# The sample tile's matmuls with 512 weight columns as two halves of 256

## The chip, the cores and the metric

One Trainium2 chip, and of it one core. The metric is the time on the device, in microseconds: 2453.55 us before the change, the median of three runs (2452.96 to 2453.56).

## The reference, cut to what matters

A two-layer encoder takes one step over 640 tokens of width 2048: 512 prompt tokens (four tiles of 128) and 128 sample tokens (8 streams of 16, one tile). A layer multiplies by three large weight matrices:

```
z    = rmsnorm(h, g_mix) @ w_in             # 2048 x 6144: u | gp | q | k | v | gr
y    = pool_mix(u) * silu(gp)               # trailing means, a map for each group
o    = groupnorm(retention(q, k, v, S0)) * silu(gr)
h    = h + concat(y, o) @ w_out             # 2048 x 2048
gate = sigmoid(rmsnorm(h, g_ple) @ w_pg)    # 2048 x 2048
h    = h + gate * (p_i @ w_ple)
```

All is float32. The change touches only how `h @ w_in`, `mix @ w_out` and `h @ w_pg` are computed for the sample tokens.

## The kernel before, in words

**Numbers in two parts.** Each float32 operand of the large products is split into a high and a low part of the type float32r, and a product x w is made of three matmuls: high by high, high by low, low by high. The parts of the activations are `Ahi` and `Alo` (128 x 16 x 640: 16 blocks of 128 input features, 640 tokens), written once for each normalized input. The parts of the weights are `Whi` and `Wlo`, two buffers of 2 x 512 columns each, filled anew all the time: SyncE loads a piece into `raw`, ScalarE rounds it to `Whi` (L511) and VectorE writes the rest to `Wlo` (L891).

**Streams.** The weight columns are taken in 40 groups of 512 (20 for each layer: `KINDS`, twelve of w_in named uq, kv and gt four times over, four of w_out, four of w_pg). `stream(q)` runs one group: it goes through the 16 blocks of the contraction (`s`, in pairs) and, for each, through the five token tiles. `tile(s, t)` issues the three matmuls of one block and one tile into bank `acc[:, t]` of PSUM, where a group's sum grows over the 16 blocks. `jobs(s)` puts small work (transposes, scores, the retention's updates) into the `side` and `osb` banks between tiles, at places written out by hand; so the order of all of TensorE's work is fixed in the code.

**Which operand stands still.** A matmul has a stationary operand of 128 x 128, loaded by a weight load of its own, and a moving one of up to 512 columns. In the streams of the kinds uq, gt, out and pg (`flipped`, 32 of the 40) the four prompt tiles keep 128 weight columns still and move 512 tokens (the branch `flipped and t < NPT`). The sample tile (t = NPT = 4) has only 128 tokens, so it keeps the tokens still and moves the 512 weight columns (the `else` branch), as all five tiles of the eight kv streams do. Such a tile is three matmuls: `Ahi` still with `Whi` moving, `Ahi` still with `Wlo` moving, `Alo` still with `Whi` moving.

**Signals.** The last matmul of the sample tile in a pair of blocks counts `w_used` (the weight buffer is free), the last of a prompt tile counts `acc_ready` (a bank may be emptied). In the profile a matmul is the helper's line L1441, a prompt tile's are named acc<-Ahi,Whi, acc<-Ahi,Wlo and acc<-Alo,Whi, and those of sample tiles and of the kv streams acc<-Whi,Ahi, acc<-Wlo,Ahi and acc<-Whi,Alo. In 8 blocks of the last stream the weight parts lie in the buffers Ahi and Alo, and the names are acc<-Ahi, acc<-Alo,Ahi and acc<-Ahi,Alo. Weight loads are listed as PEld, under the names of their matmul. A matmul whose operands are plain float32 leaves two records of each kind in the trace.

Of the kernel before, what the change touches and what calls it, by code (L numbers as in the profile page):

```python
# [10 lines left out]
P = 128  # L11
# [8 lines left out]
DH = 256  # L20
# [26 lines left out]
def order_of(q):  # L47
    n = q % G_LAYER
    return K_PG if n == 0 or n >= Q_PG else K_OUT if n >= Q_OUT else K_PLAIN
# [48 lines left out]
def freed(*key):  # L98
    return UNIT[key] + 3
# [36 lines left out]
def build(nc, a):  # L136
    with ExitStack() as ctx:
        def sb(name, shape, dt=F32):
            return ctx.enter_context(nc.sbuf_tensor(name, shape, dt))
# [6 lines left out]
        def psum(name, shape):  # L146
            return ctx.enter_context(nc.psum_tensor(name, shape, F32))
# [6 lines left out]
        Ahi = sb("Ahi", [P, KT, TOK], F32R)  # L154
        Alo = sb("Alo", [P, KT, TOK], F32R)
# [55 lines left out]
        acc = psum("acc", [P, NT, NW])  # L211
# [6 lines left out]
        def w_parts(m):  # L218


            p = m % PAIRS
            if m // PAIRS == DEPTH * G_LAYER - 1 and 2 <= p < PAIRS - 2:
                k = K_PG[2 * p - 4]
                return Ahi[:, k:k + 2, 0:NP], Alo[:, k:k + 2, 0:NP]
            return Whi[:, p % 2], Wlo[:, p % 2]
# [1207 lines left out]
        def _(pe):  # L1433
# [6 lines left out]
            def mm(out, lhsT, rhs, start=True, stop=True):  # L1440
                return nc.tensor.matmul(out, lhsT, rhs, start=start, stop=stop)  # L1441

            def stream(q, jobs=lambda s: None, first_of=None, tail=lambda s: None):


                ks, flipped = order_of(q), KINDS[q % G_LAYER] != "kv"

                def tile(s, t):
                    k = ks[s]
                    p, kk = divmod(s, 2)  # L1450
                    if s == 0 and q:
                        e, n = EMPTIED[q - 1, t]
                        pe.wait_ge(acc_out[e], n)
                    if q == 0 and s == 0:
                        pe.wait_ge(a_lo, 1)
                    elif first_of and t == 0:
                        pe.wait_ge(a_lo, (first_of[0] * 3 + first_of[1]) * KT + s + 1)
                    if first_of and first_of != (0, 0) and t == NPT and s % 4 == 0:
                        pe.wait_ge(side_free, freed("s", *first_of, s // 4))
                    last_q = q == DEPTH * G_LAYER - 1  # L1460
                    hi, lo = (part[:, kk] for part in w_parts(q * PAIRS + p))
                    first, last = s == 0, s == KT - 1
                    if flipped and t < NPT:
                        cols = slice(t * P, (t + 1) * P)
                        mm(acc[:, t], hi[:, cols], Ahi[:, k, 0:NP], first, False)
                        mm(acc[:, t], lo[:, cols], Ahi[:, k, 0:NP], False, False)
                        done = mm(acc[:, t], hi[:, cols], Alo[:, k, 0:NP], False, last)
                    else:
                        tok = slice(t * P, (t + 1) * P)
                        mm(acc[:, t], Ahi[:, k, tok], hi, first, False)  # L1470
                        mm(acc[:, t], Ahi[:, k, tok], lo, False, False)
                        done = mm(acc[:, t], Alo[:, k, tok], hi, False, last)
                    if last and (t < NPT or last_q):
                        done.then_inc(acc_ready, 1)
                    elif kk == 1 and t == (NPT - 1 if last_q and s >= 4 else NPT):

                        done.then_inc(w_used, 1)

                if q == DEPTH * G_LAYER - 1:
                    for s in range(KT - 4):  # L1480
                        if s % 2 == 0:
                            pe.wait_ge(w_lo, q * PAIRS + (s // 2 + 3))
                        for t in range(NT if s < 4 else NPT):
                            tile(s, t)
                        jobs(s)
                    pe.wait_ge(w_lo, q * PAIRS + PAIRS + 2)
                    for t in range(NPT):
                        for s in range(KT - 4, KT):
                            tile(s, t)
                    for s in range(4, KT):  # L1490
                        tile(s, NPT)
                        tail(s)
                    return
                if q == 0:

                    pe.wait_ge(first_w, 1)
                    pe.wait_ge(a_hi, 1)
                    for n, (w, x) in enumerate(((Whi, Ahi), (Wlo, Ahi), (Whi, Alo))):
                        if n:
                            pe.wait_ge(first_lo, n)  # L1500
                        for t in range(NPT):
                            mm(acc[:, t], w[:, 0, 0, t * P:(t + 1) * P], x[:, 0, 0:NP], n == 0, False)
                    for s in range(4):
                        if s == 1 or s == 2:
                            pe.wait_ge(w_lo, s // 2 + 3)
                        for t in range(0 if s else NPT, NT):
                            tile(s, t)
                        jobs(s)
                for s in range(0 if q else 4, KT - 2, 2):

                    pe.wait_ge(w_lo, q * PAIRS + (s // 2 + 3))
                    for t in range(NT):
                        tile(s, t)
                        tile(s + 1, t)
                        if t == 1:
                            jobs(s)
                    jobs(s + 1)
                pe.wait_ge(w_lo, q * PAIRS + PAIRS + 2)
                tile(KT - 2, 0)
                tile(KT - 1, 0)  # L1520
                jobs(KT - 2)
                tile(KT - 2, 1)
                tile(KT - 1, 1)
                jobs(KT - 1)
                for t in range(2, NT):
                    tile(KT - 2, t)
                    tile(KT - 1, t)
# [415 lines left out]
```

## Time and profile before

| what | us |
|---|---|
| median of three runs | 2453.55 |
| span of the profiled execution, first to last instruction | 2451.6 |
| the profiled execution's own time beyond the span | not listed by the page |
| TensorE matmul busy (PE) | 2441.2, 11192 instructions |
| TensorE weight load busy (PEld) | 2014.5, 11192 instructions |
| VectorE busy (DVE) | 1034.9 |
| ScalarE busy (ACT) | 640.3 |
| GpSimd busy (POOL) | 217.0 |

The span is divided into busy time of each engine. Matmuls are pipelined: one is listed with its start and with an end that is modelled, so two neighbours overlap in the listing, and the distance from start to start is what one costs in a row of them. Weight loads run beside matmuls. The granted clock of TensorE is 1.00 where it runs at 2.4 GHz and 0.50 at 1.2 GHz.

### The profile page before, as it was taken

The numbers are of one execution on the slowest core, as the hardware profiler recorded it, in microseconds if no ns is written. First come the engines' busy times: TensorE is split into PE (matmuls) and PEld (weight loads), VectorE is DVE, ScalarE is ACT, GpSimd is POOL, SyncE is SP. The second block draws the span as 40 slices with busy tenths as digits, with TensorE's granted clock in tenths as the row PEclk, the third lists the DMA queues.
The fourth block names the chain that finished last, engine by engine and source line by source line (L and its number), as shares of the span: only waits on it lengthen the run. The fifth ranks groups of instructions, "written<-read, shape, count | busy, mean of one in ns | idle before, by whom it ended". The sixth has DMA issues, their size and how long they took to land.

```text
span 2451.6 us, 27283 instructions
## 1 busy us (share of the span) xinstructions
PE 2441.2 (100%) x11192; PEld 2014.5 (82%) x11192; DVE 1034.9 (42%) x1591; ACT 640.3 (26%) x1004; POOL 217.0 (9%) x328
## 2 busy tenths in 40 slices
PE   9999999999999999999999999999999999999998
PEld 8888888888888888888888888888888888888887
DVE  6343443443455234444543434434434542344445
ACT  6212211221233213322432122122122232233223
POOL 2101101101101000000020110110110100000000
PEclk9999999999999999999999999999999999999999
DMA  7343243243243333223242432432432443322323
GB/s 231 100 122 118 81 129 119 80 130 118 80 122 123 99 99 108 74 78 112 81 151 79 138 112 78 131 119 79 125 117 87 117 127 116 112 78 78 95 69 112
DMA packets 181004, 264.84 MB, mean 108 GB/s; under 512 B 16816, under 2 KB 128752, under 8 KB 179600
## 3 DMA queue, kind: packets, MB, share of 16 engines
q1 hardware_dynamic: 143904, 173.05, 23.0%
q0 software_dynamic: 22976, 76.22, 9.5%
q10 hardware_dynamic: 14000, 13.83, 2.4%
q8 instruction: 88, 1.44, 0.2%
q14 instruction: 36, 0.29, 0.0%
HBM read 226.02 MB, written 37.02 MB: 107 GB/s over the span
## 4 chain that ended last, share of the span: by engine, by line
PE 98%; DVE 1%; DMA 1%; ACT 0%; issue 0%; SPq 0%; POOL 0%; DVEq 0%; POOLq 0%; ACTq 0%
PE acc L1441 88%; PE side L1441 8%; PE osb L1690 1%; DMA Z<-in_x_t 1%; PE side L1536 0%; PE side L1653 0%; PE side L1593 0%; PE osb L1441 0%; DVE Z L1294 0%; DVE HT L1287 0%; DVE Alo L894 0%; PE side L1626 0%; ACT Ahi L532 0%; DVE Ss L1316 0%; ACT qT L833 0%
## 5 line engine op out<-in xcount | busy, mean ns | idle before, releaser
L1441 PE MATMUL acc<-Ahi,Whi 128*128 128x512 f32 x2016 | 797.1, 396 | 0.4 <-DVE Wlo L891 0.4
L1441 PE MATMUL acc<-Alo,Whi 128*128 128x512 f32 x2016 | 785.2, 390 | 0.0
L1441 PE MATMUL acc<-Ahi,Wlo 128*128 128x512 f32 x2016 | 784.7, 389 | 0.0
L511 ACT ACTIVATE Whi<-raw 128x1024 fp32r<-128x1024 f32 x315 | 334.1, 1061 | 1461.2 <-PE acc L1441 1447.7
L891 DVE TENSOR_TENSOR Wlo<-raw,Whi 128x1024 fp32r<-128x1024 f32 x315 | 384.8, 1222 | 742.6 <-ACT Whi L511 742.3
L1441 PE MATMUL acc<-Whi,Ahi 128*128 128x512 f32 x1144 | 448.3, 392 | 0.0
L1441 PE MATMUL acc<-Whi,Alo 128*128 128x512 f32 x1144 | 445.6, 389 | 0.0
L1441 PEld LDWEIGHTS acc<-Ahi,Whi 128*128 128x128 f32 x2016 | 378.6, 188 | 81.0 <-issue 3.4
L1441 PE MATMUL acc<-Wlo,Ahi 128*128 128x512 f32 x1144 | 445.1, 389 | 0.0
L1441 PEld LDWEIGHTS acc<-Alo,Whi 128*128 128x128 f32 x2016 | 378.5, 188 | 80.4
L1441 PEld LDWEIGHTS acc<-Ahi,Wlo 128*128 128x128 f32 x2016 | 378.9, 188 | 77.8 <-issue 1.0
L1441 PEld LDWEIGHTS acc<-Whi,Alo 128*128 128x128 f32 x1144 | 214.8, 188 | 45.2
L1441 PEld LDWEIGHTS acc<-Wlo,Ahi 128*128 128x128 f32 x1144 | 214.9, 188 | 44.0
L1441 PEld LDWEIGHTS acc<-Whi,Ahi 128*128 128x128 f32 x1144 | 214.8, 188 | 44.0
L924 DVE COPY Z<-side 128x512 f32<-128x512 f32 x40 | 27.7, 692 | 190.2 <-PE side L1441 190.2
L414 POOL DMA_DIRECT2D out_new_ret_sample<-Ss x64 | 46.7, 731 | 536.9 <-DVE Ss L1142 536.9
L894 DVE SCALAR_TENSOR_TENSOR Alo<-HT,par,Ahi 128x512 fp32r<-128x512 f32 x96 | 70.4, 745 | 6.1 <-ACT Ahi L532 6.1
L532 ACT ACTIVATE Ahi<-HT,par 128x512 fp32r<-128x512 f32 x95 | 66.2, 716 | 17.1 <-issue 16.6
L1142 DVE SCALAR_TENSOR_TENSOR Ss<-Ss,head,side 128x512 f32<-128x512 f32 x64 | 45.6, 743 | 47.0 <-PE side L1441 47.0
L935 DVE TENSOR_TENSOR Ss<-Ss,stage 128x512 f32<-128x512 f32 x71 | 51.0, 718 | 1.6 <-ACT stage L553 0.2
L1118 DVE BATCH_NORM_STATS2 st<-side 128x6 f32<-128x256 f32 x32 | 13.8, 432 | 86.9 <-PE side L1441 85.8
L409 POOL DMA_DIRECT2D Ss<-in_state_ret x64 | 46.3, 726 | 22.4 <-DMA out_new_ret_sample<-Ss 19.8
(213 smaller groups left out, 1519.2 us busy)
## 6 DMA issues: line engine op xcount, KB each, us to landing
raw<-in_w_in SPq DMA_DIRECT2D x384, 256.0 KB, 2.9
raw<-in_w_out SPq DMA_DIRECT2D x128, 256.0 KB, 3.3
raw<-in_w_pg SPq DMA_DIRECT2D x128, 256.0 KB, 3.3
Ss<-in_state_ret POOLq DMA_DIRECT2D x64, 256.0 KB, 5.2
out_new_ret_sample<-Ss POOLq DMA_DIRECT2D x64, 256.0 KB, 3.1
kv_parts<-stage ACTq DMA_DIRECT2D x16, 256.0 KB, 2.5
Z<-in_x_t POOLq DMA_DIRECT2D x4, 1024.0 KB, 5.7
Ss<-in_w_ple POOLq DMA_DIRECT2D x8, 512.0 KB, 5.3
```

Source lines behind the costliest of these rows:

```text
L409: po.dma_start(Ss[:, b % 4], st_v[l, STREAMS[b], h]).then_inc(s_in[b % 4], 16)
L414: po.dma_start(nst_v[l, STREAMS[b], h], Ss[:, b % 4]).then_inc(s_out[b % 4], 16)
L511: nc.scalar.activation(w_parts(m)[0], raw[:, p % 2], ACT.Copy).then_inc(w_hi, 1)
L532: nc.scalar.activation(Ahi[:, k, 0:NP], HT[:, k], ACT.Copy, scale=scale).then_inc(a_hi, 1)
L891: nc.vector.tensor_tensor(wlo, raw[:, p % 2], whi.bitcast(F32), ALU.subtract).then_inc(w_lo, 1)
L894: return nc.vector.scalar_tensor_tensor(out=out, in0=whole, scalar=par[:, col + k:col + k + 1], in1=lead.bitcast(F32), op0=ALU.mult, op1=A ...
L924: return lambda bank: nc.vector.tensor_copy(dst, bank[:, 0:dst.free_size()] if len(dst.shape) == 2 else bank[:, 0:dst.free_size()].rearran ...
L935: nc.vector.tensor_tensor(sqacc, sqacc, stage[:, k % 2], ALU.add).then_inc(sq_added, 1)
L1118: gn(nc.vector.bn_stats(st6[:, t], bank[:, 0:DH]))
L1142: evac(("ds", l, h, n), lambda bank: nc.vector.scalar_tensor_tensor(out=state, in0=state, scalar=head[:, C_GS:C_GS + 1], in1=bank.rearrang ...
L1441: return nc.tensor.matmul(out, lhsT, rhs, start=start, stop=stop)
L1690: last = nc.tensor.matmul(osb[rows, 0:DH], qTm[:, half, b * BLOCK:(b + 1) * BLOCK], Ss[:, j, half], start=False, stop=(part == 1 and half ...
```

## The change

For the sample tile in a flipped stream each of the three matmuls with 512 moving weight columns becomes two with 256, first and second half, into the two halves of the same bank. The stationary operand is named in each, so each has a weight load. The flag that starts a bank's sum stands on the first half of the first product of the first block alone. The prompt tiles and the kv streams are as before. No other line changes.

```
                     elif flipped:
+                        tok = slice(t * P, (t + 1) * P)
+                        for n, (x, w) in enumerate(((Ahi, hi), (Ahi, lo), (Alo, hi))):
+                            for half in range(2):
+                                cols = slice(half * DH, (half + 1) * DH)
+                                done = nc.tensor.matmul(acc[:, t, cols], x[:, k, tok], w[:, cols],
+                                                        start=first and n == 0 and half == 0,
+                                                        stop=last and n == 2, skip_group_check=True)
```

## Rows read from the trace of the kernel before

**Rows 1.** The page's busy times: engine, us, share of the span, instructions.
```profile
PE 2441.2 (100%) x11192; PEld 2014.5 (82%) x11192; DVE 1034.9 (42%) x1591; ACT 640.3 (26%) x1004; POOL 217.0 (9%) x328
```

**Rows 2.** The page's chain of what ended last: shares by engine, then by line.
```profile
PE 98%; DVE 1%; DMA 1%; ACT 0%; issue 0%; SPq 0%; POOL 0%; DVEq 0%; POOLq 0%; ACTq 0%
PE acc L1441 88%; PE side L1441 8%; PE osb L1690 1%; DMA Z<-in_x_t 1%; PE side L1536 0%; PE side L1653 0%; PE side L1593 0%; PE osb L1441 0%; DVE Z L1294 0%; DVE HT L1287 0%; DVE Alo L894 0%; PE side L1626 0%; ACT Ahi L532 0%; DVE Ss L1316 0%; ACT qT L833 0%
```

**Rows 3.** The page's groups: work xcount | busy us, mean ns | idle before, releaser.
```profile
L1441 PE MATMUL acc<-Whi,Ahi 128*128 128x512 f32 x1144 | 448.3, 392 | 0.0
L1441 PE MATMUL acc<-Whi,Alo 128*128 128x512 f32 x1144 | 445.6, 389 | 0.0
L1441 PE MATMUL acc<-Wlo,Ahi 128*128 128x512 f32 x1144 | 445.1, 389 | 0.0
L1441 PEld LDWEIGHTS acc<-Whi,Ahi 128*128 128x128 f32 x1144 | 214.8, 188 | 44.0
L511 ACT ACTIVATE Whi<-raw 128x1024 fp32r<-128x1024 f32 x315 | 334.1, 1061 | 1461.2 <-PE acc L1441 1447.7
L891 DVE TENSOR_TENSOR Wlo<-raw,Whi 128x1024 fp32r<-128x1024 f32 x315 | 384.8, 1222 | 742.6 <-ACT Whi L511 742.3
```

**Rows 4.** TensorE's groups with shapes apart, the bursts of plain float32.
```profile
L1441 PE MATMUL side<-vd,Z 128*128 128x256 f32 x128 | 32.8, 378 | 0.0
L1441 PE MATMUL acc<-Ahi 128*128 128x512 f32 x40 | 16.0, 401 | 0.0
```

**Rows 5.** The chain in order of time, 770 to 1010 us: start, us, work.
```profile
787.82 176.87 PE acc L1441 x780
```

**Rows 6.** Timeline of PE in a steady stretch: start us, us, work.
```profile
849.60 0.39 PE L1441 MATMUL acc<-Ahi,Whi 128*128 128x512 f32 x1
849.82 0.39 PE L1441 MATMUL acc<-Ahi,Wlo 128*128 128x512 f32 x1
850.05 0.39 PE L1441 MATMUL acc<-Alo,Whi 128*128 128x512 f32 x1
```

**Rows 7.** Timeline of PEld in the same stretch.
```profile
849.60 0.19 PEld L1441 LDWEIGHTS acc<-Ahi,Wlo 128*128 128x128 f32 x1
849.83 0.19 PEld L1441 LDWEIGHTS acc<-Alo,Whi 128*128 128x128 f32 x1
```

**Rows 8.** Timeline of PEld around eight matmuls of one column.
```profile
1002.99 1.08 PEld L1441 LDWEIGHTS side<-ones,Ss 128*128 128x128 f32 x8
1004.00 0.19 PEld L1441 LDWEIGHTS acc<-Ahi,Whi 128*128 128x128 f32 x1
1004.11 0.19 PEld L1441 LDWEIGHTS acc<-Ahi,Wlo 128*128 128x128 f32 x1
```

**Rows 9.** Timeline of PE around the same eight.
```profile
1003.22 0.95 PE L1441 MATMUL side<-ones,Ss 128*128 128x1 f32 x8
1004.02 0.49 PE L1441 MATMUL acc<-Ahi,Whi 128*128 128x512 f32 x1
```

**Rows 10.** Timeline of PE near the end of the kernel.
```profile
2431.17 0.63 PE L1441 MATMUL acc<-Alo,Ahi 128*128 128x512 f32 x1
2431.60 0.63 PE L1441 MATMUL acc<-Ahi,Alo 128*128 128x512 f32 x1
2432.03 0.41 PE L1441 MATMUL side<-ident,rstd 128*128 128x128 f32 x1
```

**Rows 11.** Stretches: us, busy of PE, PEld, DVE, ACT, POOL, clock, DMA share, GB/s.
```profile
850.00:860.00 10.00, 10.00 (x45) 8.27 (x45) 3.65 (x5) 1.30 (x2) 0.00 (x0) 1.00 0.24 62
2430.40:2432.40 2.00, 2.00 (x8) 1.71 (x7) 0.00 (x0) 1.27 (x2) 0.53 (x1) 0.50 0.00 0
```

**Rows 12.** Timeline of PE after a burst of small work.
```profile
187.31 0.40 PE L1441 MATMUL acc<-Ahi,Whi 128*128 128x512 f32 x1
187.55 0.40 PE L1441 MATMUL acc<-Ahi,Wlo 128*128 128x512 f32 x1
187.78 0.39 PE L1441 MATMUL acc<-Alo,Whi 128*128 128x512 f32 x1
188.01 0.40 PE L1441 MATMUL acc<-Ahi,Whi 128*128 128x512 f32 x1
...
188.48 0.40 PE L1441 MATMUL acc<-Alo,Whi 128*128 128x512 f32 x1
```

More of the change, by code:

```diff
@@ L1467, in tile @@
                         done = mm(acc[:, t], hi[:, cols], Alo[:, k, 0:NP], False, last)
+                    elif flipped:
+                        tok = slice(t * P, (t + 1) * P)
[5 more added lines that the diff above has]
+                                                        stop=last and n == 2, skip_group_check=True)
                     else:
```

## The prediction, made before the change was run

> **What bounds the kernel now.** I read the page's busy times first: matmuls are busy for 2441.2 of the 2451.6 us of the span, the next engine for 1034.9 [rows 1]. Busy matmuls alone prove little, as their ends are modelled, so I read the chain of what ended last: 98% of it is TensorE, 88% matmuls into the acc banks, and weights, DVE or DMA hardly occur [rows 2]. Third, the groups: the products that the change touches have no idle time before them, and the engines that make the weight parts wait for TensorE, ScalarE's rounding 1447.7 us in total [rows 3]. So TensorE is never fed late, and what a matmul costs more or less reaches the end one for one. Fourth, what a matmul costs: in the longest unbroken piece of the chain 780 of them take 176.87 us, 226.8 ns each [rows 5]; the timeline of the same stretch has starts 0.22 to 0.23 us apart [rows 6]. This is the price of a product now, not the 389 to 392 ns listed for one [rows 3], which contain the part that overlaps the next.
>
> **How many.** 32 flipped streams, 16 blocks, 3 products: 1536 of them. The groups bear it out: each of the three names has 1144 records, of which the kv streams hold 8 x 16 x 5 = 640 and the sample tile 504; with the 8 of the last stream that are among the x40 of other names [rows 4] that is 512 for each, 1536 in all. After the change there are 3072 matmuls of 256 columns and as many weight loads, 1536 more of each. Nothing else moves: no wait, transfer or buffer is added; the signal at the end of the tile is on its last half; the order is the same. The path is therefore 1536 times (price of two halves less 226.8 ns), and the whole question is the price of a half with its weight load.
>
> **The price of a half.** The trace has no float32r matmul of 256 columns, so I bound it.
>
> Streaming. Near the end the clock is 0.50, that is 1.2 GHz [rows 11], and there the same 512 columns go at (2432.03 - 2431.17) / 2 = 0.43 us [rows 10], which is one column per cycle (512 / 1.2 = 427 ns). At 2.4 GHz, the level of nearly all of the kernel, one column per cycle is 213.3 ns, and the steady price is 226.8. So at full clock 13.5 ns come on top of the columns of each matmul, and at half clock next to none. Does this 13.5 ns belong to the matmul (or its load), or to its columns? Each answer gives a time.
>
> The weight load. A load's record starts with the matmul before it (849.60 and 849.60) and lasts 0.19 us [rows 6, 7], so today it ends under that matmul, and costs nothing beside it. With 256 columns the cover is 107 to 113 ns. Loads can follow one another faster than 188 ns: eight with one-column matmuls go from 1003.22, where the first matmul and the second load start, to 1004.00, seven loads of 111 ns each [rows 8, 9]; and the two behind them, for float32r matmuls, start at 1004.00 and 1004.11. So a pair of load and matmul can't go below some 108 to 112 ns, which is just the streaming time of a half. The cover is gone to the last nanosecond: what the load takes beyond 112 ns shows on the path.
>
> Bounds for a half, then. From below: the pace of the loads, 111 ns, with nothing on top. From above: a load that isn't pipelined at all, its whole record of 188 ns [rows 3]. In between, half of today's price, 113.4 ns, if the excess goes with the columns; 106.7 + 13.5 = 120.2 ns, if it goes with the instruction. Which row is nearest? Plain float32 records of 256 columns in bursts of four (32 bursts, 32.8 us, so 1.025 us each, and (1.025 - 0.378) / 3 = 216 ns from start to start [rows 4]) run two passes over 256 columns, 213.3 ns, with loads of the same shape beside them and an excess of 2 ns only. [...] I read it as something that load and stream cost one another, once for each load. With halves the load stands beside all of the stream instead of beside half of it, so I take one excess per half at least: 120.2 ns. Behind a burst of small work the same matmuls stand (188.48 - 187.31) / 5 = 234 ns apart [rows 12] for some ten matmuls before they fall back to 227, so the excess can be 21 ns; that is for the upper side.
>
> **The sum.** Two halves 240.4 ns, less 226.8: 13.6 ns more, by 1536 = 20.9 us. The profiled execution gives 2451.6 + 20.9 = 2472.5 us of span; the median of the runs lies 1.95 us above the span of before (2453.55 - 2451.6), and with the same distance the time is 2474.5 us. What is hidden: nothing of the added loads but what the halves cover, counted above; VectorE, ScalarE and the queues get more slack. No stall goes, as there is none to take.
>
> One rule of the notes gives another time. The Trainium skill, page "TensorE: Matmul & The Clock Gate", section "Back-to-back issue gap", has a gap of N / 2.4 ns plus about 2.5: a split would cost 2.5 ns for each product, an estimate of 3.8 us by that page. At 512 columns the rule gives 216 ns; the trace agrees for plain float32 records and not for these (226.8). The same page, Part 3, says that a load overlaps matmuls in flight only where its row group differs; by that each added load would be bare, 107 ns by its LDWEIGHTS section, 164 us in all. The trace speaks against it, since full loads lie under full matmuls [rows 6, 7].
>
> **Rivals.**
> (a) *The excess belongs to the columns, and two halves cost what one whole does.* If reading float32r columns at full clock is limited to 512 in 226.8 ns, or 2.26 per ns, a half takes 113.4 ns, just above the loads' 111, and the time is 2453.6; with the 2 ns of excess that the float32 bursts show on each half at the edge, up to 2457. For it: the excess vanishes at half clock as a read limit would. Against: the 234 ns behind bursts [rows 12], since a fixed rate wouldn't vary with what went before; and a cover without any margin. The page's rule of 2.5 ns ends here too. This is the case on the other side: not slower.
> (b) *Faster: short streams escape the excess.* If it only builds up in a long stream, halves run at the pace of the loads, 108 to 112 ns: 216 to 224 for two, 4 to 16 us less, 2437 to 2449. For it: nothing but the two loads 0.11 us apart [rows 8]. Against: no row has float32r below 226 ns by more than rounding.
> (c) *The load becomes the bound.* The load can't start before the matmul before it has, and the stream can't start before the load is through; if load and stream share a reading path, a half is 106.7 + 21 to 27 = 128 to 134 ns, and two are 29 to 41 ns above today: 44 to 63 us, 2498 to 2517. Were nothing pipelined, 2 x 188 - 226.8 = 149 ns by 1536, 229 us, 2683. It decides as soon as a load beside a full-rate stream takes more than 120 ns. For it: loads would be reading without a pause. Against: they follow at 111 ns in the bursts, beside little streaming.
> (d) *More at the seams.* There are 256 stretches of 12 halves between 24 whole matmuls; if each disturbs the whole ones behind it like a burst of small work [rows 12], that is up to ten matmuls by 5 ns, 50 ns, 13 us on top, 2487. I count it with the forecast's own range.
> That the change doesn't do what it says would mean loads left out for the second half because it holds the same operand. The first two products of a tile already share theirs, and both have a load: PE and PEld have 11192 records each [rows 1].
>
> **How the numbers follow.** Forecast with its seams (a half at 117 to 125 ns): 2462 to 2490, chance 0.50. (a) 0.25. (b) 0.07. (c) 0.18. Predicted 2474.5. The range goes from 2452, which takes in (a), to 2500, the lower edge of (c): about 0.08 is left out below and 0.10 above. Less than 0.2% (4.9 us) is what a measurement here can't tell from no change; (b) is faster by more than that in half to all of its span, 0.06; (a) and the edge of (b) are the same, 0.24; the forecast and (c) are slower, with a little of (a)'s upper end: 0.70.
>
> **What would show it.** Two start-to-start distances in the timeline of a sample tile: 0.12 us from half to half (0.113 in (a), 0.13 or more in (c)), and in the chain's longest piece, now 176.87 us for 780 matmuls, 260 flipped tiles of which 52 are sample tiles: 156 products more, and 176.87 + 156 x 0.0136 = 179.0 us. Matmuls and loads near 12,728 records each, the loads' busy time up by 1536 x 188 ns = 289 us to some 2303 us. The prompt's matmuls still at 0.227; at 0.23 throughout, (d) is right. Waits for TensorE in ScalarE's rounding up by about 20 us. Wrong is the forecast if the halves stand at 0.113 or at more than 0.125 us, or if idle time shows before the sample tile's matmuls.

## The result, and the profile after

The changed kernel takes 2477.37 us (median of four runs, 2476.17 to 2478.83), the kernel before beside it 2453.28 us: 24.1 us slower, a ratio of 1.010 with a 95% interval of 1.0088 to 1.0111. The forecast was 2474.5 in a range of 2452 to 2500. The profiled execution is the slowest of the four, with a span of 2477.0 us.

The page's busy times, which answer to [rows 1]:

```profile
PE 2464.7 (100%) x12728; PEld 2093.9 (85%) x12728; DVE 1035.5 (42%) x1591; ACT 639.5 (26%) x1004; POOL 216.5 (9%) x328
```

The page's groups of the sample tile's halves, of the whole matmuls that are left under the same names (now the kv streams alone), and of the engine that waits, for [rows 3]:

```profile
L511 ACT ACTIVATE Whi<-raw 128x1024 fp32r<-128x1024 f32 x315 | 333.7, 1059 | 1483.7 <-PE acc L1473 1132.9
...
L1441 PE MATMUL acc<-Whi,Ahi 128*128 128x512 f32 x640 | 252.4, 394 | 0.0
...
L1473 PE MATMUL acc<-Whi,Alo 128*128 128x256 f32 x1008 | 203.1, 283 | 0.0
L1473 PE MATMUL acc<-Wlo,Ahi 128*128 128x256 f32 x1008 | 203.1, 283 | 0.0
L1473 PE MATMUL acc<-Whi,Ahi 128*128 128x256 f32 x1008 | 201.3, 282 | 0.0
L1473 PEld LDWEIGHTS acc<-Whi,Ahi 128*128 128x128 f32 x1008 | 173.4, 190 | 19.8
```

3 x 1008 halves, with 48 under the names of the last stream, are the 3072 that were counted. TensorE still waits for nobody, and the engines behind it wait for it a little longer: ScalarE's rounding waited 1447.7 us for TensorE and now 1132.9 + 336.9 = 1469.8 us. What a half costs stands in the timeline of PE (start us, us, work), at a place where a sample tile's twelve halves follow prompt tiles:

```profile
848.90 0.39 PE L1441 MATMUL acc<-Alo,Whi 128*128 128x512 f32 x1
849.13 0.40 PE L1473 MATMUL acc<-Whi,Ahi 128*128 128x256 f32 x2
849.36 0.40 PE L1473 MATMUL acc<-Wlo,Ahi 128*128 128x256 f32 x2
849.60 0.40 PE L1473 MATMUL acc<-Whi,Alo 128*128 128x256 f32 x2
849.84 0.28 PE L1473 MATMUL acc<-Whi,Ahi 128*128 128x256 f32 x1
```

Two halves stand 0.24 us before the next two; only the first pair behind a whole matmul takes 0.23. From the single starts: 113 ns for the first half, 119 for the second, 120 for each of the ten others. The timeline of PEld at the same place shows that a full load stands beside the first half too, from its start, and takes 0.12 us to the next one:

```profile
849.13 0.19 PEld L1473 LDWEIGHTS acc<-Whi,Ahi 128*128 128x128 f32 x1
849.25 0.31 PEld L1473 LDWEIGHTS acc<-Wlo,Ahi 128*128 128x128 f32 x2
```

The chain in order of time shows the same stretch as pieces (start, us, work), where [rows 5] had one unbroken piece at 226.8 ns a matmul:

```profile
849.29 1.43 PE acc L1473 x12
850.73 5.47 PE acc L1441 x24
856.19 1.43 PE acc L1473 x12
```

Twelve halves and the 24 whole matmuls of four prompt tiles make a period of 6.90 us; before it was 30 x 0.2268 = 6.80. There are 256 stretches of halves, so if all were like this one it would be 25 us; in some, small work stands between. Adding up all distances from start to start in the two traces splits the difference of the profiled executions, 25.4 us:

- 18.5 us are the halves: 3024 of them take 361.05 us (119.4 ns each, the wait named below taken out) where 1512 whole ones took 342.9, and the 48 others 0.4 us more.
- 4.8 us are whole matmuls of the prompt tiles, nearly all of it the first five *behind* the halves: where 24 follow without a break they take 5.467 us, not 5.440.
- 2.0 us are one wait near the start, where TensorE waits for VectorE's first parts: 2.39 us idle, 0.44 before.

The rest, 0.1 us, is in the kv streams and the small work.

The timeline of PE at that wait:

```profile
20.04 0.40 PE L1473 MATMUL acc<-Whi,Alo 128*128 128x256 f32 x2
22.84 0.50 PE L1441 MATMUL acc<-Ahi,Whi 128*128 128x512 f32 x1 [2.39 <-DVE Wlo L891]
```

This wait has little to do with the change: among the runs below it is absent in some and as long as 3 us in others.

One more place tells something of the price. Near the end the granted clock is 0.50 for a while, and some of the last stream's halves fall into it. Here is the stretch (us, busy of PE, PEld, DVE, ACT, POOL, clock, DMA share, GB/s) and the timeline of PE:

```profile
2455.60:2458.80 3.20, 3.20 (x17) 3.20 (x16) 0.37 (x1) 1.26 (x2) 0.39 (x1) 0.50 0.23 84
2455.62 0.63 PE L1473 MATMUL acc<-Alo,Ahi 128*128 128x256 f32 x2
2456.05 0.63 PE L1473 MATMUL acc<-Ahi,Alo 128*128 128x256 f32 x2
```

Two halves take 0.43 us there, and from the single starts both halves and loads follow at 213 to 218 ns, mostly 213 or 214. That is 256 / 1.2, one column per cycle: at half clock a half costs nothing beyond its columns although its load is as long as its stream.

### The profile page after: what moved, and what is told of

It is laid out like the page before. It is cut to its first block, busy times and chain, and to the rows that moved or that the text cites. A ratio compares the mean times of both kernels' runs of the same rounds, so it can differ in the third digit from the quotient of the medians.

```text
span 2477.0 us, 30355 instructions
## 1 busy us (share of the span) xinstructions
PE 2464.7 (100%) x12728; PEld 2093.9 (85%) x12728; DVE 1035.5 (42%) x1591; ACT 639.5 (26%) x1004; POOL 216.5 (9%) x328
## 4 chain that ended last, share of the span: by engine, by line
PE 98%; DMA 1%; DVE 1%; ACT 0%; issue 0%; SPq 0%; POOL 0%; DVEq 0%; POOLq 0%; ACTq 0%
PE acc L1441 74%; PE acc L1473 15%; PE side L1441 8%; PE osb L1698 1%; DMA Z<-in_x_t 1%; PE side L1544 0%; PE side L1661 0%; PE side L1601 0%; PE osb L1441 0%; DVE Z L1294 0%; DVE HT L1287 0%; DVE Alo L894 0%; PE side L1634 0%; ACT Ahi L532 0%; DVE Ss L1316 0%
## 5 line engine op out<-in xcount | busy, mean ns | idle before, releaser
L511 ACT ACTIVATE Whi<-raw 128x1024 fp32r<-128x1024 f32 x315 | 333.7, 1059 | 1483.7 <-PE acc L1473 1132.9
L1441 PE MATMUL acc<-Whi,Ahi 128*128 128x512 f32 x640 | 252.4, 394 | 0.0
L1441 PE MATMUL acc<-Whi,Alo 128*128 128x512 f32 x640 | 249.4, 390 | 0.0
L1441 PE MATMUL acc<-Wlo,Ahi 128*128 128x512 f32 x640 | 249.1, 389 | 0.0
L1473 PE MATMUL acc<-Whi,Alo 128*128 128x256 f32 x1008 | 203.1, 283 | 0.0
L1473 PE MATMUL acc<-Wlo,Ahi 128*128 128x256 f32 x1008 | 203.1, 283 | 0.0
L1473 PE MATMUL acc<-Whi,Ahi 128*128 128x256 f32 x1008 | 201.3, 282 | 0.0
L1473 PEld LDWEIGHTS acc<-Whi,Ahi 128*128 128x128 f32 x1008 | 173.4, 190 | 19.8
L1473 PEld LDWEIGHTS acc<-Whi,Alo 128*128 128x128 f32 x1008 | 157.2, 192 | 0.0
L1473 PEld LDWEIGHTS acc<-Wlo,Ahi 128*128 128x128 f32 x1008 | 156.4, 191 | 0.0
L1441 PEld LDWEIGHTS acc<-Whi,Alo 128*128 128x128 f32 x640 | 120.1, 188 | 25.5
L1441 PEld LDWEIGHTS acc<-Wlo,Ahi 128*128 128x128 f32 x640 | 120.3, 188 | 24.3
L1441 PEld LDWEIGHTS acc<-Whi,Ahi 128*128 128x128 f32 x640 | 120.2, 188 | 24.1
```

The source lines that it names most:

```text
L511: nc.scalar.activation(w_parts(m)[0], raw[:, p % 2], ACT.Copy).then_inc(w_hi, 1)
L1473: done = nc.tensor.matmul(acc[:, t, cols], x[:, k, tok], w[:, cols], start=first and n == 0 and half == 0, stop=last and n == 2, skip_grou ...
```

## The experiments

The forecast took 120.2 ns for a half; 120.0 was measured. But the number could be right for a wrong reason, so the runs vary what a half is made of. They all change the same loop of the sample tile; only the pieces, or the number of stationary tokens, differ. The theories are called A to F in the expectations. The comparison is the kernel before on the same chip: 2452.33 us for the first four runs, 2453.29 for the next four, 2451.9 for the last three. All but one are single runs, so differences of a few us are read from the traces and not from the times. The distance of a piece is that from its start to the next start, in the trace's single records. Where pieces are shorter than their loads, a matmul's record starts before its load is through, and the wait is in its own distance. A second measure helps there: in the row of whole matmuls the load for the next piece starts 3 ns after each matmul, so the distance from load to load tells when the streams themselves follow one another.

### Unequal pieces: 384 + 128

```
-                            for half in range(2):
-                                cols = slice(half * DH, (half + 1) * DH)
+                            for a, b in ((0, 384), (384, 512)):
```

> The 512 columns go as 384 + 128. Three theories of why a half of 256 columns costs 120.0 ns from start to start. A, once per pair: a weight load and its matmul cost columns / 2.4 + 13.3 ns. B, columns and load: float32r columns go at 2.26 per ns (0.443 ns each, so 113.3 for 256) and a load beside such a stream takes 120 ns; the pair costs the larger of the two. C, load size: the stream goes at 2.4 per ns and loses 13.3 ns to a load of 128 columns, in proportion to the load's columns. Here: the 384 columns cost 173.3 ns by A and C and 170.0 by B. The 128 columns cost what loads allow: 120 by B, 111 to 120 by A and C. A product is 284 to 293 ns, 58 to 67 more than whole, and the time 2542 to 2556 us by A and C, about 2550 by B; the distance in the trace decides.

2548.57 us, 96.2 above. The first piece behind a whole matmul starts 171 ns before the next, and the 128 columns have a distance of 58 to 60 ns. That is 0.443 ns a column (170.0 and 56.7) and not columns / 2.4 + 13.3 (173.3 and 66.6). So A falls on the distances, though not on the time, and the 13.5 ns on a whole matmul belong to its columns. The timeline of PE; each line is a piece of 384 and one of 128, and the second and third pair are 0.28 and 0.29 us, as the load of the longer piece starts only with the piece of 128 and isn't done when that is through (from load to load it is 108 ns for the 128 columns and 178 for the 384, 171 for the first):

```profile
860.95 0.39 PE L1441 MATMUL acc<-Alo,Whi 128*128 128x512 f32 x1
861.18 0.39 PE L1472 MATMUL acc<-Whi,Ahi 128*128 128x384 f32 x2
861.41 0.45 PE L1472 MATMUL acc<-Wlo,Ahi 128*128 128x384 f32 x2
861.69 0.45 PE L1472 MATMUL acc<-Whi,Alo 128*128 128x384 f32 x2
861.98 0.39 PE L1472 MATMUL acc<-Whi,Ahi 128*128 128x384 f32 x1
```

### Quarters: 4 x 128

```
+                            for a, b in ((0, 128), (128, 256), (256, 384), (384, 512)):
```

> The 512 columns go as four times 128, which stream in 53 to 57 ns, so only the weight load bounds a pair. It measures how fast loads follow one another beside a float32r stream. B: 120 ns each, because that is the load's own time beside such a stream: 480 ns a product, 253 more, 2453 + 389 = 2842 us. A and C: a load alone takes 108 to 112 ns as in the kernel before's one-column matmuls, so 432 to 448 a product and 2769 to 2793 us; the 120 of a half was then stream plus excess, not the load.

2813.36 us, 361 above: between the two expectations. The quarters named by Whi and Wlo stand 110.3 ns apart on average, and their loads 111.7, so B's claim that a load takes 120 ns beside any float32r stream is false. A load takes as long as in [rows 8], 111. These 6048 quarters make 323.5 us of the difference. Another 18.1 are prompt tiles behind the quarters: the chain shows 2.63 us for 24 quarters and 5.55 for the next 24 whole matmuls, 0.11 us over the 5.44 of before.

```profile
868.76 2.63 PE acc L1472 x24
871.39 5.55 PE acc L1441 x24
```

Of this 0.11 us, 0.06 is on the first whole matmul, most likely as it waits for its own load, which began 0.06 us before it (at 871.16). The timeline of PE has it 0.30 us before the next, where 0.23 is usual:

```profile
871.22 0.45 PE L1441 MATMUL acc<-Ahi,Whi 128*128 128x512 f32 x1
871.52 0.40 PE L1441 MATMUL acc<-Ahi,Wlo 128*128 128x512 f32 x1
```

Some 13.0 us more are the 96 quarters of the last stream under its other names, and 6.8 us the small work. Here the clock comes in: after small work near the end (24 matmuls of one column, then transposes) it is 0.50 for 34.1 us, from 2769.9, against 3.4 us at the same place in the kernel before. The quarters in it follow at 213 ns, and the 96 take 19.3 us where 112 ns each would be 10.8, so about 8.5 of the 13.0 are the clock's. The stretch (us, busy of each engine, clock, DMA share, GB/s):

```profile
2770.00:2804.00 34.00, 34.00 (x161) 34.00 (x160) 7.99 (x15) 4.33 (x8) 0.88 (x2) 0.50 0.24 92
```

### Half the load, whole stream

```
+                            for a, b in ((0, 512),):
+                                m = P if first and n == 0 else 64
+                                done = nc.tensor.matmul(acc[0:m, t, a:b], x[:, k, t * P:t * P + m], w[:, a:b],
```

> Whole matmuls of 512 columns as before the change, but after a group's first product the stationary operand holds only 64 of the sample tile's 128 tokens (the sums of the other 64 tokens are left out). The weight load has half the columns, the stream is the same. A: 226.7 ns a product as before, 2453 us. B: 226.7 ns, 2453 us. C: half the excess, 220.0 ns, 1504 products by 6.7 ns = 10 us less, 2443 us.

2456.48 us, 4.1 above and not 10 below. The chain has 1.37 to 1.38 us for the six and 5.44 to 5.46 for the 24 behind: no matmul became cheaper with a load of half the size.

```profile
863.54 5.44 PE acc L1441 x24
868.98 1.37 PE acc L1473 x6
870.35 5.46 PE acc L1441 x24
```

C falls: the excess on a whole matmul doesn't shrink with its load. (It is a little dearer, the distances vary from 224 to 236 ns where they were 226 or 227; why smaller loads bring this about is open.)

### Half the load, halves

The same edit with the pieces (0, 256), (256, 512).

> Halves of 256 columns as in the change, but with a stationary operand of 64 tokens after a group's first product (the sums of the other 64 tokens are left out). A: the excess belongs to the pair, 120.0 ns a half, the change's 2477 us. B: the load is off the path (some 60 ns), the columns alone bound a half, 113.3 ns, about 2453 to 2458 us. C: 106.7 + 6.7 = 113.3 ns, the same; B and C are told apart by the whole matmuls with 64 tokens.

2460.13 us, 7.8 above. Four of five halves stand 113 to 114 ns apart (the first two of a stretch 117, as a rule), in the middle of a stretch too: pairs of them stand 0.22 to 0.23 us apart in the timeline of PE.

```profile
856.16 0.39 PE L1473 MATMUL acc<-Wlo,Ahi 128*64 128x256 f32 x2
856.38 0.39 PE L1473 MATMUL acc<-Whi,Alo 128*64 128x256 f32 x2
856.61 0.39 PE L1473 MATMUL acc<-Whi,Ahi 128*64 128x256 f32 x2
856.84 0.39 PE L1473 MATMUL acc<-Wlo,Ahi 128*64 128x256 f32 x2
```

The chain's period is 6.83 us, against 6.90 in the change:

```profile
869.75 1.37 PE acc L1473 x12
871.12 5.46 PE acc L1441 x24
876.59 1.37 PE acc L1473 x12
```

Same number of instructions, same columns moved, and two thirds of the loss are gone. So the loss isn't in splitting as such: of a half's 120.0 ns, 113.3 are its columns, and 6.7 are there with 128 stationary tokens and not with 64. 3072 x 6.7 ns = 20.6 us; 18.5 were measured for the halves in the change, whose first in each stretch doesn't pay it. With 64 tokens not only the load is halved, but also the rows of the bank that a matmul writes. No run here separates the two; that whole matmuls became no cheaper with 64 is a weak sign against the writing.

### 320 + 192

```
+                            for a, b in ((0, 320), (320, 512)):
```

> The 512 columns go as 320 + 192. From the runs so far: B's column price holds (384 columns 170 ns, 128 columns 57 to 58 ns, 0.443 ns each), and loads follow at 108 to 111 ns beside short streams. B: the first piece behind a whole matmul stands 142 ns before the next; in the steady state a product is one load-bound wait of 110 to 120 ns for the longer piece to start plus its 142 ns, 252 to 262 ns, 25 to 35 more than whole: 2492 to 2507 us. A (13.3 ns once per pair) has 147 ns for the 320 columns and 240 to 267 for a product, 2474 to 2515 us; the 142 or 147 decides.

2501.05 us, 47.8 above. The first piece stands 143 to 144 ns before the next, B's 142 more than A's 147, and the 192 columns at 84 to 90, where 85.0 is their column price. In the chain twelve pieces take 1.52 us, 253 ns a product with the cheaper first one; from the fourth on it is 258 to 263 ns, above the 142 of the longer stream and the 111 of one load. From load to load the 192 columns take 108 or 109 ns, a load's time, and the 320 take 142 at first and 147 to 153 later: it is the longer stream that has become slower.

```profile
869.07 1.52 PE acc L1472 x12
870.59 5.48 PE acc L1441 x24
```

### 192 + 192 + 128

```
+                            for a, b in ((0, 192), (192, 384), (384, 512)):
```

> Three pieces, 192 + 192 + 128 columns: streams of 85, 85 and 57 ns, all below a load's 110. Does a stream beside it stretch the load? B as first told (120 ns beside any float32r stream): 360 ns a product, 133 more, 2658 us. D: a load takes 108 to 111 ns alone and is stretched only in so far as the stream beside it leaves no gap: 111 to 116 ns each, 333 to 348 a product, 2617 to 2640 us.

2628.39 us, 175 above, in D's range. Streams of 85 ns stand beside loads now, and the loads still follow at 0.11 us, 111.7 ns from the single starts as beside the quarters. The timeline of PEld: three loads from 860.93 to 861.27, three from there to 861.61.

```profile
860.93 0.41 PEld L1472 LDWEIGHTS acc<-Wlo,Ahi 128*128 128x128 f32 x3
861.27 0.41 PEld L1472 LDWEIGHTS acc<-Whi,Alo 128*128 128x128 f32 x3
861.61 0.19 PEld L1472 LDWEIGHTS acc<-Whi,Ahi 128*128 128x128 f32 x1
```

So a stream that fills three quarters of the load's time doesn't stretch it.

### Only the third product in halves

```
+                            for a, b in ((0, 256), (256, 512)) if n == 2 else ((0, NW),):
```

> Only the third product (low part of the tokens by high part of the weights) goes as two halves, the other two whole: 512 products, each split alone between whole ones. A: 13.3 ns each, 6.8 us, 2460 us. B and D: the first half follows at 113 ns, since its load had been done under a whole matmul and the next load has run beside a stream from its start, and the second at 114 to 120, so 227 to 233 ns, 0.3 to 6.6 ns more: 0.2 to 3.4 us, plus what the two seams of each stretch disturb in the whole matmuls behind (14 ns a stretch in the change, now twice: up to 7 us). Total 2454 to 2463 us; the distances of the halves tell.

2462.52 us (median of 5, ratio 1.0036, interval 1.0022 to 1.0050), 9.2 above, at the upper end of the range of B and D. A's 6.8 is no further off, so the time doesn't decide; the distances do: two halves take 227 to 236 ns together (231 on average, where A has 240) and cost 2.3 us in sum. The whole matmuls behind them cost more than they do: 2.7 us in the prompt tiles, 3.9 in the two whole products of the sample tile. A split pair between whole matmuls is nearly free itself and disturbs what follows. The timeline of PE: the whole matmuls behind the pair at 850.66 stand 0.23 and 0.24 apart.

```profile
850.66 0.40 PE L1472 MATMUL acc<-Whi,Alo 128*128 128x256 f32 x2
850.90 0.40 PE L1472 MATMUL acc<-Whi,Ahi 128*128 128x512 f32 x1
851.13 0.40 PE L1472 MATMUL acc<-Wlo,Ahi 128*128 128x512 f32 x1
851.37 0.39 PE L1472 MATMUL acc<-Whi,Alo 128*128 128x256 f32 x2
```

### Halves in the kv streams too

```
-                    elif flipped:
+                    elif True:
```

> The halves also in the eight kv streams, for all five tiles: 1920 products more, in unbroken rows of halves. If 120.0 ns a half is the steady state of load beside stream, wherever it stands, each costs 13.3 ns more: 25.5 us on top of the change's 2477, 2503 us. If the price depends on the sample tile's place between prompt tiles, or grows in a long row, it will differ by more than 3 us from that.

2503.49 us, as expected to 0.5 us. In an unbroken row of the chain 180 halves take 21.59 us, 119.9 ns each:

```profile
105.84 21.59 PE acc L1472 x180
```

So 120 ns is the steady state wherever halves stand, and the sample tile's place doesn't matter.

### 272 + 240

```
+                            for a, b in ((0, 272), (272, 512)):
```

> The 512 columns go as 272 + 240. Known by now: columns cost 0.443 ns each (a stream of 256 is 113.3 ns), loads of 128 columns with shorter streams beside them follow at 110 to 112 ns, and yet 256 columns with such a load cost 120.0, more than either. F: beside a stream without a gap the load itself takes 120 ns; then 272 columns (120.4 ns of stream) cost 120 to 121 and 240 (106) cost 120 as well if the stream still leaves next to no gap: 240 to 241 ns a product, the change's time, 2477 us. E: the 120 arises only where stream and load are nearly equally long and each has to wait for the other: 272 costs 120.4, 240 costs the load's 112: 232 to 234 ns, 8 to 12 us above before, 2462 to 2467 us.

2476.55 us, 24.6 above, the time that F gave; but not its distances. The first 272 columns behind a whole matmul stand at 121 ns, about their 120.4, and the later ones at 125 to 130; the 240 at 109 to 112. From load to load it is the same, 124 to 128 and 110 to 112. So the load isn't stretched to 120 (then 240 would cost that), and it isn't only a wait of the nearly equal either (then 272 would cost 120.4). What is stretched is the stream of the longer piece, by 7 or 8 ns in the steady state, and about as much in 320 + 192 (150 over 142) and 384 + 128 (178 over 170). A half has 6.7. Neither theory holds as it was put.

```profile
867.86 1.42 PE acc L1472 x12
869.28 5.48 PE acc L1441 x24
```

### Halves with 112 and with 96 stationary tokens

The edit of the halves with 64 tokens, with 112 and with 96 in its place.

> Halves of 256 as in the change, with a stationary operand of 112 tokens after a group's first product (the sums of the other 16 tokens are left out). A load of 112 columns is 112/128 of 111, 97 ns, and of 120, 105 ns: both below the stream's 113.3. F and B: 113.3 to 114 ns a half, the time of the halves with 64 tokens, 2460 us. E: if the two hinder each other whenever they are close, some 115 to 118 ns, 2465 to 2472 us.

> Halves of 256 with a stationary operand of 96 tokens after a group's first product (the sums of the other 32 tokens are left out). A load of 96 columns is 83 to 90 ns, far below the stream's 113.3, so by every theory but A 113.3 to 114 ns a half and 2460 us; by A 120 ns and 2477 us. With the halves of 64, 112 and 128 tokens it draws the line along which the load's size is or isn't on the path.

2471.39 us (19.5 above) and 2473.00 us (21.1), of which a wait at the start as in the trace of the change takes 2 to 3 us. The chains, with 112 tokens and then with 96:

```profile
866.75 1.41 PE acc L1473 x12
868.16 5.45 PE acc L1441 x24
```

```profile
868.41 1.40 PE acc L1473 x12
869.81 5.46 PE acc L1441 x24
```

Both expectations miss: a load of 96 columns (its record is 161 ns long, a full one's 188 to 192) still costs. The mean distance of the 3024 halves, the wait at the start taken out, is 114.0 ns with 64 tokens, 116.5 with 96, 117.6 with 112 and 119.4 with 128. With 112 tokens nearly all stand between 115 and 119, with 96 they scatter from 112 to 121. So it isn't simply a load that has become too long for its cover: the price of a half rises with the stationary tokens, from 64 to 128, and the loads of 96 and 112 should still fit under the stream. The reading that fits best is that a load beside a stream slows that stream, and the more of the half it lies beside, the more. It is argued and not shown. It doesn't explain why the first piece behind a whole matmul is spared though a full load stands beside it (113 ns for a half, 115 from load to load, and 171 for 384 columns where later ones take 178), and the rows written change together with the load. It is told from distances and not from an access that could be seen; what the two contend for stays open.

No variant that computes everything came nearer than 9 us to the kernel before, which has the longest pieces and no seams of this kind.

## Why the prediction was right, point by point

**TensorE bounds the kernel, and its matmuls' price reaches the end one for one.** Right: each split's time follows from its period in the chain (0.10 us by 256 for the change is 25 us, measured 24.1; 0.03 for the halves with 64 tokens is 7.7, measured 7.8; both periods are rounded to 0.01 us, 2.6 us in the sum).

**3072 halves, 1536 more loads, nothing else moved.** Right, 12,728 records of each kind. That no stall is added was right but for the 2.0 us at the start of the profiled execution.

**The price of a half, 120.2 ns.** Right in size (120.0), wrong in its working. The forecast put the 13.5 ns that a whole matmul has above 512 / 2.4 down as "something that load and stream cost one another, once for each load", and added it once per half. In its place the runs showed two things that give the same sum by luck. The excess of a whole matmul belongs to its columns, 0.443 ns each: first pieces behind a whole matmul take 171 ns for 384 columns, 144 for 320, 121 for 272, 113 for 256, 86 for 192 and 58 for 128, and a whole one takes no less with half the load. This is what rival (a) said, and with columns alone the loss would have been near nothing. So a half has 6.7 ns of this excess, not 13.5. The rest of its price, another 6.7 ns, comes with the stationary tokens and is most likely load against stream, the mechanism of rival (c), at less than its 128 to 134 ns. Whole matmuls don't pay it in the steady state; the likely reason, argued and in line with the halves of 64 tokens, is that their load lies beside no more than half of the stream. The forecast's remark that the load now stands beside all of it was the good part of that step.

**The argument from plain float32.** That 216 ns for its records showed no excess was taken to say that load and full-rate stream hinder each other. It fits a price of float32r's columns as well, as the forecast had noted of the half clock [rows 10, 11]; these rows couldn't tell the two apart, and the text chose.

**The load's pace of 111 ns as a floor.** Confirmed at 111.7 ns by the quarters and by 192 + 192 + 128. By the Trainium skill's page "TensorE: Matmul & The Clock Gate", section "LDWEIGHTS (loading the stationary operand)", 128 columns at 1.2 per ns are 107 ns, 5 below what these runs measured at a granted clock of 1.00. The rule in Part 3 of that page, that a load overlaps matmuls in flight only where its row group differs, would by the forecast's estimate have given 164 us. The runs contradict it: 24.1 were measured, with a full load under each matmul.

**The seams (d).** Right in kind: 24 whole matmuls at 5.467 us, not 5.440. It was five matmuls by some 5 ns, not ten, and 4.8 us in all, not the 13 at most. That is more than the forecast's miss of 3 us: the halves themselves came out at 18.5 us for the 20.9 said, and the two errors partly cancel. The forecast counted the seams in the range and not in the sum.

**What would show it.** The distance of 0.12, ScalarE's wait (+22 us, about 20 said) came. The load's busy time didn't: 2093.9 us, not 2303. Each record is 188 to 192 ns long, but at a distance of 120 they overlap, and busy time counts the overlap once. The forecast multiplied durations where it should have multiplied distances.

## What to carry to other kernels

Before a moving operand is split, compare three numbers from the trace: the columns' price from start to start, the pace at which loads follow one another, and how much of each stream its load covers. Where stream and load are about equally long, neither is hidden, and both together cost more than the larger (113.3 and 111 gave 120.0 at a granted clock of 1.00; at 0.50, 213 and 213 gave 213). A forecast that hits the number says little on its mechanism; changing the column count alone and then the stationary operand alone tells apart what one split confounds.

## What wasn't expected of the hardware

Float32r columns move at 0.443 ns each at a clock of 1.00, in pieces of 128 to 512 behind a whole matmul; at a clock of 0.50 they moved at one per cycle, in whole matmuls and in halves. A load of 128 columns takes 108 to 112 ns at a clock of 1.00 and 213 at 0.50. In a row of pieces with full loads the longer stream comes out some 7 or 8 ns dearer than its columns, whether it has 256, 272, 320 or 384 of them, but not where it is the first behind a whole matmul. After a disturbance the whole matmuls behind run at up to 236 ns and settle at 226.7: after five behind halves, after ten or eleven behind small work or quarters. Of the 0.11 us that quarters leave, half is something else, the 0.06 us on the first whole matmul. Halving the stationary tokens of whole matmuls made the kernel 4.1 us slower, not faster.
